# Two shifts in a half-group schedule: the key products of cached attention, and the gate rows of an mLSTM

**Profiler page.** How to read it: one execution, slowest core, us unless ns; L and a number is a source line. 1 busy time by engine, 2 the same in 40 slices (tenths; PEclk the granted TensorE clock), 3 DMA queues, 4 the chain that set the end, 5 groups by cost and what they waited for, 6 DMA issues and landing times.

```text
span 720.6 us, 15199 instructions
## 1 busy us (share of the span) xinstructions
PE 695.6 (97%) x5563; PEld 646.0 (90%) x5563; DVE 450.9 (63%) x894; ACT 295.9 (41%) x568; POOL 313.9 (44%) x229
## 2 busy tenths in 40 slices
PE   6989999999999999899989999999999999999996
PEld 6988788868778787699989999999999999999996
DVE  4497989875433347435688696765748567485133
ACT  6242643635352223126555534343353353444222
POOL 6227998912323144144436805325070441706531
PEclk9999899999999999999999999999999999999999
DMA  7726898834556859733301333323133131433103
GB/s 239 233 95 196 267 283 256 242 114 136 174 162 196 281 192 160 256 94 113 117 1 60 118 117 104 91 100 119 58 116 116 58 116 60 131 105 117 59 1 120
DMA packets 88633, 100.41 MB, mean 139 GB/s; under 512 B 5374, under 2 KB 64338, under 8 KB 88570
## 3 DMA queue, kind: packets, MB, share of 16 engines
q1 hardware_dynamic: 74566, 92.91, 41.2%
q10 hardware_dynamic: 14004, 6.67, 3.9%
HBM read 92.92 MB, written 6.64 MB: 138 GB/s over the span
## 4 chain that ended last, share of the span: by engine, by line
PE 82%; DVE 8%; ACT 3%; issue 2%; DMA 2%; POOL 1%; SPq 1%; ACTq 0%; DVEq 0%; POOLq 0%
PE acc L895 7%; PE acc L896 7%; PE acc L897 7%; PE acc L1399 5%; PE acc L1398 5%; PE acc L1400 5%; PE acc L1364 4%; PE acc L1365 4%; PE acc L1366 4%; PE scr L1399 3%; PE scr L1400 3%; PE scr L1398 3%; PE scr L1364 3%; PE scr L1365 3%; PE scr L1366 3%
## 5 line engine op out<-in xcount | busy, mean ns | idle before, releaser
L895 PE MATMUL acc<-act_hi,w_hi 128*128 128x256 f32 (+1 forms) x416 | 123.8, 298 | 1.2 <-DVE zT L2476 1.2
L896 PE MATMUL acc<-act_lo,w_hi 128*128 128x256 f32 (+1 forms) x416 | 119.1, 286 | 0.0
L897 PE MATMUL acc<-act_hi,w_lo 128*128 128x256 f32 (+1 forms) x416 | 118.7, 285 | 0.0
L1994 POOL TENSOR_TENSOR h_lo<-relu,h_hi 128x520 fp32r<-128x520 f32 x32 | 44.5, 1392 | 166.2 <-ACT h_hi L1785 165.8
L1949 POOL TENSOR_TENSOR prod<-kv,Qb 128x1024 f32<-128x1024 f32 x32 | 85.8, 2712 | 34.5 <-DVE S L2178 18.4
L1484 POOL TENSOR_TENSOR w_lo<-raw,w_hi 128x1024 fp32r<-128x1024 f32 x20 | 47.6, 2381 | 95.0 <-ACT w_hi L1477 95.0
L895 PEld LDWEIGHTS acc<-act_hi,w_hi 128*128 128x128 f32 x416 | 80.1, 193 | 8.6 <-issue 5.7
L896 PEld LDWEIGHTS acc<-act_lo,w_hi 128*128 128x128 f32 x416 | 80.3, 193 | 0.0
L897 PEld LDWEIGHTS acc<-act_hi,w_lo 128*128 128x128 f32 x416 | 80.0, 192 | 0.0
L2495 DVE TENSOR_TENSOR xT<-acc,xT 128x260 f32<-128x260 f32 x64 | 26.4, 427 | 54.9 <-PE acc L1400 54.9
L2476 DVE TENSOR_TENSOR zT<-acc,rstd 128x264 f32<-128x264 f32 (+1 forms) x56 | 23.5, 423 | 52.4 <-PE acc L897 49.7
(11 more groups left out here) (422 smaller groups left out, 2314.6 us busy)
## 6 DMA issues: line engine op xcount, KB each, us to landing
kv<-in_cache_k_dram SPq DMA_DIRECT2D x64, 256.0 KB, 3.5
kv<-in_cache_v_dram SPq DMA_DIRECT2D x64, 256.0 KB, 3.2
raw<-in_w_up_dram SPq DMA_DIRECT2D x16, 1024.0 KB, 5.4
raw_d<-in_w_down_dram SPq DMA_DIRECT2D x12, 1024.0 KB, 5.1
raw<-in_w_in_dram SPq DMA_DIRECT2D x14, 512.0 KB, 5.7
raw<-in_w_in_dram SPq DMA_DIRECT2D x7, 1024.0 KB, 6.9
x_tok<-in_x_prompt_dram SPq DMA_DIRECT2D x8, 512.0 KB, 8.3
raw<-in_w_out_dram SPq DMA_DIRECT2D x4, 1024.0 KB, 7.4
```

Of the source, the lines that this page charges most:

```text
L895: pe.matmul(out, w_hi[:, slot, k, :], hi[k][:, cols], start=(n == 0), stop=False)
L896: pe.matmul(out, w_hi[:, slot, k, :], lo[k][:, cols], start=False, stop=False)
L897: mm = pe.matmul(out, w_lo[:, slot, k, :], hi[k][:, cols], start=False, stop=(n == KT - 1))
L1994: pool.tensor_tensor(h_lo[:, t, :], relu2[:, t % 2, :], h_hi[:, t, :].bitcast(F32), ALU.subtract).then_inc(s_hs_lo, 1)
```

**Starting point.**

| | us |
|---|---|
| time, median of 3 | 722.25 |
| time of the profiled execution | 722.32 |
| its span | 720.6 |
| TensorE busy | 695.6 |
| VectorE busy | 450.9 |
| GpSimd busy | 313.9 |
| ScalarE busy | 295.9 |

**Reference program.**

```python
z = xn @ w_in                       # q, k, v of both groups, output gate, and 8 gate columns
# cached attention of the samples: every cached key against the sample's query
gate = jnp.einsum('bhtd,bhnd->bhtn', q_blk, k_mean)      # mean key of each block of 256
_, idx = lax.top_k(gate, top)
s_sel = jnp.einsum('bhtd,bhtjsd->bhtjs', q_blk, k_sel) * scale
...
# gate rows of the mLSTM
lf = jax.nn.log_sigmoid(f_pre)
b = jnp.cumsum(lf, axis=-1)
m_t = jnp.maximum(b + m[..., None], jnp.max(D, axis=-1)) # D = b_t - b_s + i_s, causal
```

**Change tried.**

`chunk_slot(n)` is the half group of the product of chunk n. It goes from 8, 8, 9, 10, 10, 11, 12, 12, ... 29 to 6, 6, 7, 8, 9, 9, 10, 11, ... 29. The loads of the key pages are sorted into the load order by the same function. The gate rows go from half groups 5, 6, 7 to 10, 11, 12, 13, their transposes from 9 to 15.

```diff
 def chunk_slot(n):
 
-    return 8 + 11 * n // 16
+    return 6 + 12 * n // 16
@@ def plan():
     at(4, ("gates", 0), ("qs_tok",))
-    at(5, ("qb", 0), ("qb", 1), ("rows_f",), ("rows_sum",))
-    at(6, ("rows_max",), ("rows_M",))
-    at(7, ("rows_s",), ("rows_end",))
-    at(9, ("gcols",))
+    at(5, ("qb", 0), ("qb", 1))
+    at(10, ("rows_f",), ("rows_sum",))
+    at(11, ("rows_max",))
+    at(12, ("rows_M",))
+    at(13, ("rows_s",), ("rows_end",))
+    at(15, ("gcols",))
```

**Outcome.** Change in run time: +1.2%.

The kernel after took 731.22 us (median of 3 runs, 730.86 to 732.85) against 722.25 us, a ratio of 1.0122 with a 95% interval of 1.01 to 1.0145: slower by 9.0 us. The profiled execution has a span of 729.5 us, against 720.6. TensorE's busy time is the same (694.9 us, before 695.6); what grew is its idle time, in two stops.

A forecast was written before the change was run, and what follows sets the result against it. TensorE sets the end, but waits for VectorE where the change acts. A stop 5 to 8 us longer, some 3 us won early and 1 or 2 us given back were summed to about +5 us: 727 us, between 717 and 733.

The forecast's parts named there:

- less loss early: Between 45 and 57 us TensorE loses about 2.4 us, as gate rows keep evacuations back; the change removes this.
- a longer stop of TensorE at half group 14: TensorE, waiting for the first attention maxima, would stand 5 to 8 us longer at half group 14.
- low clock again: After the stop at half group 14 TensorE meets half clock again; before the change this cost some 3 us.
- 1 or 2 us given back: From 75 us on TensorE is full; VectorE's two sums less return 1 or 2 us.
- the shift of the maxima: First attention maxima, behind half group 13's evacuation, come at 77 to 81 us instead of 72.3.
- the early gain: With the rows gone from their old place, TensorE is some 3 us ahead by half group 10.
- The evacuation of half group 11: In VectorE's queue, walked with durations from the profile, it comes at about 67.5 us, 64.3 before.
- The mis-sized term: TensorE's stop at half group 14, 5 to 8 us longer, with the rows taken at about 13 us of VectorE.
- the length of the rows: The gate rows take about 13 us of VectorE, now in half groups 10 to 12, ahead of the first maxima.
- GpSimd goes on at about 47 us: GpSimd, idle 13.9 us until the first sum before the change, resumes at about 47 us.
- it never rests there: GpSimd runs without rest beside the rows in half groups 10 to 12, so row instructions meeting products end after them.
- The way to the other side: VectorE's and GpSimd's larger head start absorbs the rows; losses of 2.4 + 2.3 + 3 us mostly go, about 716 us; faster 0.32.

**Why the prediction was right, and where its sizes were off.**

The main cause of the 9.0 us: the gate rows, put at half groups 10 to 13, stand in VectorE's queue directly ahead of the maxima of the first attention tile, for which TensorE has to wait, and GpSimd's products of keys run at the same time and stretch the rows. The maxima start at 83.7 us in place of 72.7. With the rows alone moved, the kernel took 731.16 us, as with the full change (731.22); with the products alone moved 722.46 us, against 722.12 us for the kernel before beside it; and with the full change, but the products of chunks 4 to 9 cut to one column, 721.3 us, with the maxima back at 73.0 us. So the place of the rows makes the loss, and most of its size is the products' doing: without them five instructions of the rows and one w_lo piece (VectorE's subtraction that makes the low part of a piece of weights) are 9.9 us shorter in all.

- The direction and the mechanism were forecast: less loss early, a longer stop of TensorE at half group 14, low clock again. All three are in the trace. 727 us was forecast, in a range of 717 to 733; 731.2 us is near the upper end, and it took some luck, as the largest term was too small (below).
- The forecast of +5 us doesn't follow from its terms if they are simply added: a stop 5 to 8 us longer, less 3 us won early, less 1 or 2 us given back, is 0 to +4 us. It comes out only if the 5 to 8 us are the shift of the maxima (77 to 81 us against 72.3), which has the early gain in it. That shift was 11.1 us. What was measured adds up like this: stops 11.1 us longer, 2.35 us won early, 1.1 us more for the low clock, 0.9 us at the start of the kernel, and some 2 us given back later. The last fits the size that was forecast for two sums less on VectorE, but no run isolates it.
- The early gain was put at "some 3 us" by half group 10. From 36 to 60 us TensorE was busy for all 24 us after and for 21.65 us before, so 2.35 us. It was put down to evacuations that the rows keep back; these were 1.2 us of it. The other 1.2 us were the transposes of the rows on TensorE, then at half group 9, which waited for the rows themselves.
- The evacuation of half group 11 was put at about 67.5 us, that of 13 with the maxima behind it at 77 to 81 us. They came at 69.3 and 81.0 us, and the maxima only at 83.7 us: 2.7 us behind that evacuation, as the last four row instructions (2.3 us, of which one that met a product took 1.95) stand between the two. The forecast had the maxima directly behind the evacuation.
- The mis-sized term is the stop of TensorE, and behind it the length of the rows. They were taken at about 13 us of VectorE; in the old place, where two of them met a product, they took 11.4 us. In the new place they took 16.7 us, where some 8 us would be their length if none met one: five of them met products, 8.5 us in all. So TensorE stood 4.4 + 9.0 us where it had stood about 2.3 us, 11 us longer, not 5 to 8. The stop of 4.4 us was not named in the forecast: transposes of keys, behind half group 13's projection, wait for the evacuation of half group 11.
- The low clock was expected to cost as much as before. It cost 4.4 us of work against 3.2: the clock fell twice, once in each of the two stops.
- That GpSimd goes on at about 47 us was right (48.7 us), but it was worth nothing: the products are let go by VectorE's sums, and the sums had got behind the rows. From 59.3 to 65.9 us GpSimd sat idle again, and about 3 us at a time three times between 71.6 and 86.2 us, so that it never rests there was wrong. The five meetings happened all the same.
- The way to the other side, that the head start absorbs the rows, needed VectorE to have room for the rows ahead of the maxima. It had hardly any: it was idle for 1.88 us at 60.7 us, while it waited for a row instruction on ScalarE, and in all windows from 63 to 84 us it was busy for 2.93 to 3.00 of 3 us.

The early loss of 2.35 us that the change removed was real, but it was the smaller half of an exchange: the same rows cost TensorE 2.35 us where only evacuations and their own transposes were waiting behind them, and 11 us of stops directly ahead of maxima that TensorE asks for one half group later.

**What to carry to other kernels.**

Before a chain of small instructions is moved out of the way, look at what stands behind it in the new place: here the distance in time to the next result that the bottleneck engine asks for mattered more than how full the stretch was. Cost the chain in the new place by what runs on the other engines there, not by its durations in the old one; here instructions of 0.14 to 0.7 us became 2 to 2.8 us under GpSimd's products. And moving a producer forward gave nothing here, as its buffers are freed by an engine whose queue was full: with the products alone moved the kernel took 722.46 us against 722.12.

**What the runs showed of the hardware.**

- A VectorE instruction on 4 partitions by 8 elements took 1.95 us against 0.14 us, because a product of 128 x 1024 on GpSimd was running; with that product cut to one column it took 0.14 us in the same place. The length of the wait went by the product and not by the size of the one that waits: 4 x 512 elements took 2.49 us against 0.67.
- By kind, on 4 partitions, alone and under a running product: tensor_tensor from SBUF 0.67 and 2.49 us, scalar_tensor_tensor 0.69 and 2.76, cast 0.40 and 2.55, a scan 1.21 and 3.28. The reductions over products stayed at 1.16 to 1.22 us each, also while a product ran (the one at 54.46 us in the kernel after took 1.22 us in the middle of the group of four), and evacuations from PSUM at 0.40 to 0.43 us. The Trainium skill, SBUF — State Buffer, section Who interferes with whom, says the same of both: a tensor_reduce never contends on this chip, and an instruction with at most one SBUF input outside the two-port modes doesn't either.
- It goes both ways: the product at 80.14 us in the kernel after, which started while a w_lo piece ran on VectorE (79.90 to 81.10 us), took 3.17 us; the median of all 32 products before is 2.40 us.
- The granted clock fell from 1.00 to 0.50 of full speed, which is the lower of its two levels (1.2 GHz), during a stop of TensorE of 4.36 us (65.4 to 69.75 us): it reads 1.00 from 66 to 67 us and 0.50 from 68 us. It came back to 1.00 by 75 us, with TensorE at work, and fell again in the next stop, of 9.04 us.
